# The last four units of a streamed down-projection, multiplied chunk by chunk

## The diff under test

The last four units of `v` in each layer are no longer multiplied one unit after the other. TensorE waits for all four, and then takes chunk after chunk, each with its four products; the four units are counted as used in the last chunk. Between the chunks stand the norm's sums of chunks 0 to 5, two at a time, so that the norm is left with those of chunks 6 and 7. The last fold moves from ahead of unit 255 to ahead of unit 252, the one before it from 236 to 232, and the pace of the gathers is set to end four units earlier.

```diff
-FOLD_AT = [164, 188, 212, 236, 255]
-PACE = [(16, 0), (SPREAD_AT, 44), (NK, STEPS), (248, 2 * STEPS)]
+FOLD_AT = [164, 188, 212, 232, 252]
+PACE = [(16, 0), (SPREAD_AT, 44), (NK, STEPS), (244, 2 * STEPS)]
...
         def norm(li):
             if li % 2:
-                for k in range(DC):
+                for k in range(DC - 2, DC):
                     last = add_up(li, k)
...
-            def v_unit(it, i, first=False, last=False):
+            def v_unit(it, i, first=False):
...
                     ins = pe.matmul(y_bank(c), ring[:, i % RING, c * P:(c + 1) * P], row,
-                                    start=first and c % 2 == 0, stop=last, skip_group_check=True)
-                    if last and c in (1, 3, 5):
+                                    start=first and c % 2 == 0, stop=False, skip_group_check=True)
+                ins.then_inc(units_used, 1)
+
+            def last_units():
+
+                for k in range(RING):
+                    pe.wait_ge(landed[k], 16 * ((base + NK - RING) // RING + 1))
+                for c in range(DC):
+                    for k in range(RING):
+                        ins = pe.matmul(y_bank(c), ring[:, k, c * P:(c + 1) * P], w3[:, NK - RING + k, :], start=False,
+                                        stop=k == RING - 1, skip_group_check=True)
+                        if c == DC - 1:
+                            ins.then_inc(units_used, 1)
+                    if c in (1, 3, 5):
                         ins.then_inc(sem("y_done"), 1)
-                ins.then_inc(units_used, 1)
+                    if c in (3, 5, 7):
+                        for k in range(c - 3, c - 1):
+                            add_up(2 * L + 1, k)
...
-            for k in range(at, NK):
-                v_unit(0, k, last=(k == NK - 1))
+            assert at == NK - RING
+            last_units()
             unit[0] += NK
```

## What the kernel has to compute

```python
ub = jnp.take(u, ib, axis=0)
a = jax.nn.gelu(jnp.einsum('td,ted->te', xb, ub), approximate=False)
vb = jnp.take(v, ib, axis=0)
out = jnp.einsum('te,ted->td', a * gb, vb)            # PEER: gated experts, down-projection
x = layer_norm(DN_ALPHA * x + out, g, b)              # mean and variance over 1024 features
```

## Baseline

| what | value |
|---|---|
| time, median of 3 | 2098.74 us (2093.82 to 2102.52) |
| profiled execution, its own time | 2101.08 us |
| its span | 2099.2 us |
| TensorE (PE) busy | 2058.4 us, 98% of the span |
| VectorE (DVE) busy | 1119.9 us, 53% |
| ScalarE (ACT) busy | 587.8 us, 28% |
| GpSimd (POOL) busy | 977.9 us, 47% |
| mean granted TensorE clock | 0.993 |
| chain that ended last, TensorE's share | 91% |

### Its profile

The page is one execution under the profiler, slowest core; times in us unless marked ns, Lnnn a source line. Parts: engine busy times, 40 slices in busy tenths (PEclk is TensorE's granted clock), DMA queues, the critical chain, the costliest instruction groups (busy, mean ns, idle before and its releaser), DMA issues.

```text
span 2099.2 us, 36455 instructions
## 1 busy us (share of the span) xinstructions
PE 2058.4 (98%) x13436; PEld 1907.3 (91%) x13436; DVE 1119.9 (53%) x2558; ACT 587.8 (28%) x1219; POOL 977.9 (47%) x732
## 2 busy tenths in 40 slices
PE   9999999999999999999999989999999999999997
PEld 8965446799999999999999877999999999999997
DVE  5425555509993688333333452289945894333333
ACT  6634343253244333200000251532443332000001
POOL 7801111161798877522222351615988775222220
PEclk9999999999999999999999998999999999999999
DMA  7548998544999888999999823438999889999994
GB/s 262 180 156 352 379 354 336 188 141 141 332 345 338 302 277 276 322 350 333 339 344 337 236 97 136 160 110 312 339 344 312 272 276 314 350 332 337 340 341 168
DMA packets 150905, 585.83 MB, mean 279 GB/s; under 512 B 17085, under 2 KB 17829, under 8 KB 141337
## 3 DMA queue, kind: packets, MB, share of 16 engines
q1 hardware_dynamic: 92712, 335.37, 45.5%
q0 software_dynamic: 57808, 248.14, 33.4%
q10 hardware_dynamic: 288, 1.08, 0.1%
HBM read 543.01 MB, written 41.51 MB: 278 GB/s over the span
## 4 chain that ended last, share of the span: by engine, by line
PE 91%; DVE 3%; DMA 2%; ACT 2%; issue 2%; POOL 1%; POOLq 0%; ACTq 0%; SPq 0%; DVEq 0%
PE pa L428 47%; PE pa L647 30%; PE pb L428 13%; DMA raw<-in_units 2%; POOL split L1858 1%; DVE big L1664 1%; ACT big L1324 0%; DVE big L1405 0%; DVE top L1403 0%; DVE xl L1417 0%; POOL split L1866 0%; DVE halves L1664 0%; DVE big L1783 0%; DVE big L1779 0%; PE pb L763 0%
## 5 line engine op out<-in xcount | busy, mean ns | idle before, releaser
L428 PE MATMUL pa<-big,raw 128*128 128x184 f32 (+1 forms) x4736 | 805.2, 330 | 2.8 <-DMA raw<-in_units 1.4
L428 PEld LDWEIGHTS pa<-big,raw 128*128 128x128 f32 x4736 | 759.9, 191 | 33.6 <-issue 8.6
L647 PE MATMUL pa<-big,raw 128*128 (+1 forms) x4096 | 643.1, 319 | 1.0 <-DMA raw<-in_units 0.6
L647 PEld LDWEIGHTS pa<-big,raw 128*128 128x128 f32 x4096 | 638.1, 190 | 3.1 <-issue 2.8
L1586 DVE SCALAR_TENSOR_TENSOR scb<-big,scb 128x1024 f32<-128x1024 f32 x90 | 116.6, 1295 | 227.2 <-DMA big<-in_units,big 227.0
L428 PE MATMUL pa<-xh,split 128*128 128x264 f32 x1184 | 219.1, 285 | 3.7 <-POOL split L1858 2.0
L1929 POOL DMA_INDIRECT big<-in_units,big x96 | 102.8, 1071 | 247.1 <-PE pa L647 143.4
L1023 ACT CAST split<-raw 128x512 fp32r<-128x512 f32 x152 | 87.5, 618 | 437.5 <-DMA raw<-in_units 372.9
L428 PEld LDWEIGHTS pa<-xh,split 128*128 128x128 f32 x1184 | 183.8, 188 | 7.3 <-issue 4.7
L1937 POOL TENSOR_TENSOR big<-big,x_rows_sb 128x1024 f32<-128x1024 f32 x80 | 189.6, 2369 | 1.5
L1858 POOL TENSOR_TENSOR split<-raw,split 128x512 fp32r<-128x512 f32 x128 | 164.1, 1307 | 49.5 <-ACT split L1023 49.3
(11 more groups left out here) (291 smaller groups left out, 2096.5 us busy)
## 6 DMA issues: line engine op xcount, KB each, us to landing
raw<-in_units SPq DMA_DIRECT2D x636, 512.0 KB, 5.1
big<-in_state_in POOLq DMA_DIRECT2D x20, 1024.0 KB, 9.2
out_state_out<-big POOLq DMA_DIRECT2D x20, 1024.0 KB, 9.3
halves<-in_state_in POOLq DMA_DIRECT2D x12, 1024.0 KB, 8.5
out_state_out<-halves POOLq DMA_DIRECT2D x12, 1024.0 KB, 11.6
out_c_prompt<-big POOLq DMA_DIRECT2D x4, 1024.0 KB, 7.3
big<-in_skeys POOLq DMA_DIRECT2D x2, 1024.0 KB, 7.0
big<-bias_rows POOLq DMA_DIRECT2D x1, 2048.0 KB, 18.7
```

The source lines that it names most:

```text
L428: return pe.matmul(out, lhs, rhs, start=start, stop=stop)
L647: ins = pe.matmul(y_bank(c), ring[:, i % RING, c * P:(c + 1) * P], row, start=first and c % 2 == 0, stop=last, skip_group_check=True)
```

## Forecast, written ahead of the run

TensorE was taken as the limit where the change acts. The second layer's 2.9 us and the first's 8.4 made about 11 us, of which 10 were taken: 2108.5 us, 8 in 10 between 2102 and 2114.

## Measured

Run time went up by 0.82%.

The changed kernel takes 2116.91 us in the median of six runs (2108.39 to 2122.6), against 2098.99 us before (six runs, 2093.82 to 2102.52): slower by 0.8%, ratio 1.0082, 95% interval 1.0058 to 1.0107.

A forecast was written before the change was run, and what follows sets the result against it.

The forecast's parts named there:

- That TensorE was the limit, without a gap, and that moving sums and fold would take no work away: Both layers' ends: TensorE runs fold, unit and sums (1.69, 2.59, 3.57 us) gaplessly; moving only changes what follows the last product.
- That TensorE would idle 2.6 us per layer for the fourth unit: Last units, each layer: unit 255's load lands 4.2 us after issue, the fold covers 1.69; TensorE idles some 2.6 us.
- The 1 us taken off: Whole sum, about 11 us: 10 taken, since landings may be quicker without gathers.
- That ScalarE's casts of the next two units would hold up the first layer's squares: First layer's norm: ring slots come free together, casts precede the norm, squares start 3.1 us later.
- a shorter row of sums that would not be won back: First layer's norm: the 2.7 us of six sums moved ahead of the last product are not won back.
- That six sums would stand ahead of the last product: Each layer's end: six sums ahead cost 2.7 us, the tail is 2.4 us shorter; net +0.3 us per layer.
- The step that failed: Sum over both layers' ends: second layer 2.9 us, first 8.4; about 11 us, of which 10 taken.
- The rival of the forecast: Both layers' ends: four units early, casts hidden, only shorter tails count, at most 2 x 2.4 us: 2094 us; no separate chance.

## Looking back

### Why the prediction was wrong

The direction was right (2108.5 us forecast, slower by about 10 us), the size was not: the change cost 17.9 us by the medians, and 2116.91 us lies above the range of 2102 to 2114.

The main cause of the slower time is that TensorE now waits for transfers in three places, 10.7 us in all, and that each wait costs a second time, 6.0 us in all, because the granted clock falls in it. Chunk by chunk, the last four units can only start when all four are in the ring, but the fourth is loaded only when the unit four places ahead has been used; that is a wait in each layer. In the first layer the four buffers are also set free together and late, so that the next units land late, ScalarE's casts of them come late, and the norm's squares, which stand behind the casts in ScalarE's program, too. A run that took only the last two units chunk by chunk, and left everything else of the change in, had 2099.26 us, the time of the kernel before. The trace of the changed kernel gives the account:

| term | forecast | measured |
|---|---|---|
| TensorE's wait for the fourth unit, two layers | 2 x 2.6 us | 2.90 + 2.82 us |
| the norm's sums that stand ahead of the last product, less those no longer behind it | 2 x 0.3 us, and 2.4 more in the first layer, where the late casts were to take the gain away | 0 (the 2.4 is part of the next term) |
| the norm's squares started late by ScalarE's casts, first layer | 3.1 us | 5.01 us (5.47 - 0.46 behind the first centring) |
| products at half clock behind the three waits | nothing | 2.73 + 1.57 + 1.71 us |
| sum | about 11 us, of which 10 were taken | 16.7 us |

- **That TensorE was the limit, without a gap, and that moving sums and fold would take no work away.** Right. With two units instead of four, all the moved work in place and no new wait, the time was that of before (ratio 1.0001, 0.9988 to 1.0014). What the reordering was to hide was already time in which TensorE worked.
- **That TensorE would idle 2.6 us per layer for the fourth unit.** Right in mechanism and nearly in size (4.2 less the fold's 1.69 is 2.5): its load landed 4.28 and 4.20 us after its issue, the fold covered some 1.7 us of it, and TensorE was idle for 2.90 and 2.82 us. The 1 us taken off because landings might be quicker without gathers did not come.
- **That ScalarE's casts of the next two units would hold up the first layer's squares.** Right: all four buffers came free together, the second of the next units landed 4.94 us after its issue, and ScalarE started the squares 5.47 us behind VectorE's first centring instead of 0.46. The forecast split this between a later start of the squares (3.1 us) and a shorter row of sums that would not be won back (2.4 of the 2.7 us it named); together 5.5 us were forecast for what measured 5.0. With the casts moved behind the norm's square root, the squares started 0.47 us behind the centring.
- **That six sums would stand ahead of the last product.** A misreading of the code: the third pair comes behind the last chunk. Four sums stand ahead and four behind, and these cover VectorE's additions of the last two chunks, so that TensorE does not wait for them. The term is 0, not 0.3 us per layer, and hardly matters.
- **The step that failed: the sum held only waits, and every product in it was costed at full clock.** In the profile after, the granted clock is 0.50 in the first products behind each wait, and it had been 1.00 ahead of it. The 16 first products of the last units took 7.96 and 6.79 us, the sums of squares 5.54. With products that nobody reads put into the waits, which let no transfer come sooner, the clock stayed at 1.00 and the same products took 5.23, 5.22 and 3.83 us, 6.0 us less; the whole took 2110.73 us, 6.2 us less. That is the missing third of the cost, and the forecast of 11 us for the rest is close to the 11.9 us that remained.
- **The rival of the forecast**, that all units would be there early and 4.8 us could be won, did not occur: both transfers ended the idle time in the trace.

The Trainium skill (TensorE: Matmul & The Clock Gate, section "HAM oscillation — how this bites in real kernels") describes a kernel whose products start cold because a wait for DMA stands ahead of them; the trace agrees, with 0.50 behind each of the three waits. That waits as short as the 2.90 and 2.82 us here are followed by slow products is shown by these rows. The kernel before had a warning of its own in its trace: in the second layer's attention TensorE waits 3.96 us for ScalarE, and in the stretch behind that wait, from 1260 to 1265 us, the granted clock is 0.50.

### What to carry to other kernels

Taking several buffered units together empties and fills the ring all at once: it puts the landing of the youngest of them on the path, and whoever prefetches into these buffers next starts that much later. Take no more of them together than leaves enough work ahead to cover a landing (here two of four, behind a fold and two units, against 4.2 us). And when a wait is added to a busy TensorE, price it twice: the wait, and the slower products behind it; filling it with products that nobody reads gives the second part back but not the first (6.2 of 17.9 us here).

### What the runs showed of the hardware

- The clock fell in each of four bare waits ahead of the last units: 2.90 and 2.82 us in the changed kernel, 2.71 and 2.83 us with the casts moved. What it cost varied: 16 products took 7.96, 6.79, 8.12 and 7.68 us behind them, against 5.23 at full clock. Ahead of each wait stood the fold, 1.85 us of products with 16 columns each. Behind a fold with no wait (two units chunk by chunk) the clock was 1.00; whether the wait without a fold ahead of it would have lowered the clock, no run here shows.
- VectorE's scaling of one chunk, 0.48 us otherwise, took 1.50 us while GpSimd ran its subtractions beside it (with the casts moved behind the square root); three of them ended 4.32 us after the first had begun. The Trainium skill (SBUF — State Buffer, section "SBUF: two separate sides") says that the two share a port pair which one of them holds for a whole instruction, and that this takes in a VectorE operation with two inputs from SBUF beside a GpSimd operation that reads SBUF. The scaling reads two tiles, the subtractions read the loaded units, and the rows agree with that; no run here took the port apart from other reasons. VectorE's centring, which reads one of its operands from PSUM, was not slowed: eight took 2.81 us while the same subtractions ran beside all of them (two units chunk by chunk, first layer) and 2.81 us without them (second layer).
